# Stick attention in a two-block transformer: the suffix sums in split form, with the softplus divided into a high and a low part

## The chip, the cores and the metric

One core of a Trainium2 chip runs the whole program in one launch. Its engines work side by side and meet at semaphores: TensorE (PE, matrix products; its weight loads are listed apart, as PEld), VectorE (DVE), ScalarE (ACT), GpSimd (POOL) and SyncE (SP, which issues the weight transfers). The metric is the device time of one execution, in microseconds (us).

## The reference, cut to what matters

The program runs a first block (pooling, stick-breaking attention, memory attention) and a second of two layers. The change lies in the stick-breaking attention of the first block: 8 heads of 64 features on 512 positions, in 4 query blocks of 128.

```python
z = jnp.einsum('bqhd,bkhd->bhqk', qb, kb).astype(jnp.float32) * scale
mask = s_idx[None, :] < t_idx[:, None]
log_beta = jax.nn.log_sigmoid(z)
log_1m_beta = jnp.where(mask, jax.nn.log_sigmoid(-z), 0.0)
cum = jnp.cumsum(log_1m_beta, axis=-1)
log_a = log_beta + cum[..., -1:] - cum
a = jnp.where(mask, jnp.exp(log_a), 0.0)
outs.append(jnp.einsum('bhqk,bkhd->bqhd', a.astype(v.dtype), vb))
```

With softplus(z) = -log_sigmoid(-z), a query's log weight on a key is z minus the sum of the softplus over that key and all later keys below the query: a suffix sum along the keys.

## The kernel before, in words

Features lie on partitions, the 512 positions along the free axis. A float32 product runs on TensorE as two passes. Most products here avoid that: an operand is divided into a high part, rounded to the type fp32r, and a low part, what is left; `three` (L335) adds three products of fp32r parts, each in one pass. A weight tile (128 x 1024, 24 such triples for 8 blocks of rows) comes by DMA into one of 5 slots; ScalarE writes its high part (`hi_to`, L299), VectorE its low part (`lo_to`, L306), four tiles ahead of TensorE's use. SyncE loads a slot again once TensorE has finished the tile that was in it.

The first block's input projection has 24 such tiles (`in1`). Tiles 10 to 21 are the values, keys and queries of the four pairs of heads, in that order for each pair; the last two are the memory attention's queries. VectorE brings a finished tile from PSUM to its home in `p1` (`take`, L1435). A pair p is then worked off as follows; f is 13 + 3p.

- TensorE: scores of both heads (`stick_scores`), by blocks of keys, in six units (three blocks of columns, 384, 384 and 512 wide, times two heads); tiles f and f + 1; the suffix sums (`stick_suffix`, L1152); tile f + 2; the turn of the next pair's values; the weighted values (`stick_values`).
- For each unit, softplus goes VectorE (`lowest`, min with 30), ScalarE (`softplus`, Exp and Ln), VectorE (`highest`, max), GpSimd (`mask`, zero above the diagonal). The result is `sp`, in float32.
- `stick_suffix` adds to the scores, in PSUM, the product of a matrix of -1 (all ones, or a triangle on the diagonal block) with the `sp` of each later key block. For one head these are products on 128; 256, 128; 384, 256, 128; 512, 384, 256, 128 columns: ten, so 20 for a pair, over 5120 columns.
- ScalarE takes the exponential of each unit (`weights`), GpSimd masks it, and TensorE forms the values from it.

After the last pair come the memory attention's keys and values (`mem_kv`, four tiles on 256 columns) and the output projection. The order on each engine is written out by hand in `one_pe`, `one_act`, `one_dve` and `one_pool`; waits on semaphores tie them, and each engine takes its own list from top to bottom.

Of the kernel before, what the change touches and what calls it, by code (L numbers as in the profile page):

```python
# [7 lines left out]
ALU = mybir.AluOpType  # L8
# [99 lines left out]
IN1_ORDER = ([POOL_V, POOL_V + 1] + GATES + [first + p for p in range(PAIRS) for first in (SB_V, SB_K, SB_Q)]  # L108
             + [MEM_Q, MEM_Q + 1])
IN1_AT = {tile: t for t, tile in enumerate(IN1_ORDER)}  # L110
IN1_HOME = {tile: n for n, tile in enumerate(GATES + IN1_ORDER[10:16] + [POOL_V, POOL_V + 1] + IN1_ORDER[16:24])}
STICK_FROM = 13
IN2_ORDER = ([first + p for p in range(PAIRS) for first in (NA_Q, NA_K, NA_V)]
             + [first + p for p in range(PAIRS) for first in (RET_K, RET_Q, RET_V)]
# [33 lines left out]
def build(nc, dr, ctx, start):  # L148
    sems = {}

    def sem(name):
        if name not in sems:
            sems[name] = ctx.enter_context(nc.semaphore(name))
        return sems[name]

    def at(name, shape, kb, dt=F32):
        return nc.alloc_sbuf_tensor_at(name, shape, dt, offset=start + int(kb * KB))
# [99 lines left out]
    mix_hi = at("mix_hi", [P, KT, S], ST + 16, F32R)  # L257
    mix_lo = at("mix_lo", [P, KT, S], ST + 32, F32R)
    sp = at("sp", [P, 2, 1280], ST + 48)
    aw = at("aw", [P, 2, 1280], ST + 68)  # L260
    pooled = at("pooled", [P, S], ST + 58)
    psum_s = at("psum_s", [P, 2, S], ST + 60)
# [32 lines left out]
    def hi_to(act, q):  # L295
        for q in range(split_to["hi"], min(q + 1, len(SLOTS))):
            act.wait_ge(w_load[q % RING], 16 * (q // RING + 1))
            w = slot_width(q)
            nc.scalar.activation(w_hi[:, q % RING, 0:w], raw[:, q % RING, 0:w], ACT.Copy).then_inc(hi_done, 1)  # L299
            split_to["hi"] = q + 1  # L300

    def lo_to(dve, q):
        for q in range(split_to["lo"], min(q + 1, len(SLOTS))):
            dve.wait_ge(hi_done, q + 1)
            w = slot_width(q)
            nc.vector.tensor_tensor(w_lo[:, q % RING, 0:w], raw[:, q % RING, 0:w], w_hi[:, q % RING, 0:w].bitcast(F32),  # L306
                                    ALU.subtract).then_inc(lo_done, 1)
            split_to["lo"] = q + 1
# [4 lines left out]
    def split_ahead(name, t):  # L313
        if name == "in2":
            return PLAN[name]["slot0"] + (8 + t // 2 if t < 8 else t + AHEAD)
        return PLAN[name]["slot0"] + max(min(t, 5) + 8, t + AHEAD) if name in SUMS else last_slot(name, t) + AHEAD
# [7 lines left out]
    def tile_gone(eng, name, t):  # L324
        eng.wait_ge(evac, EVAC[name, t])
# [765 lines left out]
    z_done, na_done, e_done, sp_done, spm_done = sem("z_done"), sem("na_done"), sem("e_done"), sem("sp_done"), sem("spm_done")  # L1091
    la_done, a_done, am_done, y_done, y_read = sem("la_done"), sem("a_done"), sem("am_done"), sem("y_done"), sem("y_read")
    mixhi, mixlo = sem("mixhi"), sem("mixlo")

    msq_done, mms_done, mln_done, mn_done = sem("msq_done"), sem("mms_done"), sem("mln_done"), sem("mn_done")
    mh_done, mvp, mvc, ms_rdy = sem("mh_done"), sem("mvp"), sem("mvc"), sem("ms_rdy")
# [10 lines left out]
    def key_block(buf, e, j, width=None):  # L1107
        return buf[:, e, SPCOL[j]:SPCOL[j] + (KW[j] if width is None else width)]

    def span(buf, e, b):  # L1110
        return buf[:, e, ZCOL[b]:ZCOL[b] + ZW[b]]
# [4 lines left out]
    def zkeys(j, e):  # L1116
        home, col = {3: (6, 256), 2: (6, 0), 1: (4, 0), 0: (2, 0)}[j]
        return bank[home + e][:, col:col + KW[j]]
# [31 lines left out]
                        mm.then_inc(z_done, 1)  # L1150

    def stick_suffix(pe, p):  # L1152
        for b, js in enumerate(((3, 2), (1,), (0,))):
            for e in range(2):
                pe.wait_ge(spm_done, ZU * p + 2 * b + e + 1)
                for j in js:
                    for jj in range(j, TT):
                        mm = nc.tensor.matmul(zkeys(j, e)[:, (jj - j) * P:KW[j]], C["neg_tri"] if jj == j else C["neg_ones"],  # L1158
                                              key_block(sp, e, jj), start=False, stop=jj == TT - 1, skip_group_check=True)
                mm.then_inc(la_done, 1)  # L1160

    def stick_values(pe, p):
# [139 lines left out]
    def one_act(act):  # L1302
        def softplus(p, n):
            u = ZU * p + n
            z = span(sp, n % 2, n // 2)
            act.wait_ge(na_done, u + 1)
            nc.scalar.activation(z, z, ACT.Exp).then_inc(e_done, 1)
            act.wait_ge(e_done, 2 * u + 1)
            nc.scalar.activation(z, z, ACT.Ln, bias=1.0).then_inc(e_done, 1)

        def weights(p, n):
            act.wait_ge(la_done, ZU * p + n + 1)
            if p:
                act.wait_ge(y_done, p)
            nc.scalar.activation(span(aw, n % 2, n // 2), zblock(n // 2, n % 2), ACT.Exp).then_inc(a_done, 1)
# [70 lines left out]
        turned_v(0)  # L1386
        for p in range(PAIRS):
            f = STICK_FROM + 3 * p
            for n in range(4):
                softplus(p, n)  # L1390
            hi_to(act, split_ahead("in1", f))
            softplus(p, 4)
            softplus(p, 5)
            hi_to(act, split_ahead("in1", f + 1))
            if p == PAIRS - 1:
                square(0)
                square(1)
            for n in range(ZU):
                weights(p, n)
            if p + 1 < PAIRS:  # L1400
                hi_to(act, split_ahead("in1", f + 2))
                turned_v(p + 1)
# [29 lines left out]
    def one_dve(dve):  # L1432
# [10 lines left out]
        def tile(t):  # L1443
            lo_to(dve, split_ahead("in1", t))
            take(t)
# [12 lines left out]
        def lowest(p, n):  # L1458
            dve.wait_ge(z_done, ZU * p + n + 1)
            if p:  # L1460
                dve.wait_ge(la_done, ZU * p)
            nc.vector.tensor_scalar(span(sp, n % 2, n // 2), zblock(n // 2, n % 2), 30.0, None, ALU.min).then_inc(na_done, 1)

        def highest(p, n):
            u = ZU * p + n
            dve.wait_ge(e_done, 2 * u + 2)
            z = span(sp, n % 2, n // 2)
            nc.vector.tensor_tensor(z, zblock(n // 2, n % 2), z, ALU.max).then_inc(sp_done, 1)

        def gate(p):  # L1470
            dve.wait_ge(y_done, p + 1)
            nc.vector.tensor_tensor(P1(SB_G + p), bank[2][:, :], P1(SB_G + p), ALU.mult).then_inc(y_read, 1)
# [58 lines left out]
        for p in range(PAIRS):  # L1531
            f = STICK_FROM + 3 * p
            for n in range(ZU):
                lowest(p, n)
            for n in range(4):
                highest(p, n)
            tile(f)
            highest(p, 4)
            highest(p, 5)
            tile(f + 1)  # L1540
            if p + 1 < PAIRS:
                tile(f + 2)
            else:
                kv_tile(0)
                norm(0)
                kv_tile(1)
                norm(1)
                kv_tile(2)
                kv_tile(3)
            if p == 0:  # L1550
                pool_gate()
            if p == PAIRS - 1:
                low(0)
                low(1)
                norm(2)
                norm(3)
            gate(p)
# [23 lines left out]
        low(7)  # L1581

    def one_pool(pool):
        tile_gone(pool, "in1", 1)
        pool.wait_ge(poolc_load, 16)
        for t in range(2):
            u, cur, w = P1(POOL_V + t), P1(POOL_V + t), 1
            lo_stop = 2 if t == 0 else 8
            for stage in range(2 if t == 0 else 4):
                nxt = psum_s[:, stage % 2, :]  # L1590
                link("pool", pool, nc.gpsimd.tensor_copy(nxt[:, 0:w], cur[:, 0:w]))
                link("pool", pool, nc.gpsimd.tensor_tensor(nxt[:, w:S], cur[:, w:S], cur[:, 0:S - w], ALU.add))
                w *= 2
                cur = nxt
                if w == lo_stop:
                    link("pool", pool, nc.gpsimd.tensor_tensor(pooled[0:DH, :], cur[0:DH, :], invc[0:DH, t, :], ALU.mult))
            link("pool", pool, nc.gpsimd.tensor_tensor(pooled[DH:P, :], cur[DH:P, :], invc[DH:P, t, :], ALU.mult))
            nc.gpsimd.tensor_tensor(u, pooled[:, :], u, ALU.subtract).then_inc(pooled_done, 1)

        def mask(buf, n, done, count, out):  # L1600
            e, b = n % 2, n // 2
            pool.wait_ge(done, count)
            for j in ((2, 3), (1,), (0,))[b]:
                diag = key_block(buf, e, j, P)
                sel_ = nc.gpsimd.affine_select(out=diag, in_=diag, compare_op=ALU.is_gt, fill=0.0, base=0, pattern=[[1, P]],
                                               channel_multiplier=-1)
            sel_.then_inc(out, 1)

        for p in range(PAIRS):
            for n in range(ZU):  # L1610
                mask(sp, n, sp_done, ZU * p + n + 1, spm_done)
            for n in range(ZU):
                mask(aw, n, a_done, ZU * p + n + 1, am_done)
# [842 lines left out]
```

## Time and profile before

| what | before |
|---|---|
| time, median of 3 runs | 1865.22 us (1862.23 to 1865.87) |
| profiled execution | 1862.75 us, its span 1861.0 us |
| TensorE busy | 1753.3 us, 94% of the span |
| VectorE, ScalarE, GpSimd busy | 1152.9, 773.2, 174.5 us |
| mean granted clock of TensorE | 0.976 |
| stretch of the four pairs | about 93 to 210 us from the span's start |

Times in rows are us from the start of the span; ns stands where a mean of one instruction is given. A matrix product's length in a row holds its way through the array as well, so products overlap: the spacing of starts, not the length, tells what one costs in a stream.

### The profile page before, as it was taken

The numbers are of one execution on the slowest core, as the hardware profiler recorded it, in microseconds if no ns is written. First come the engines' busy times: TensorE is split into PE (matmuls) and PEld (weight loads), VectorE is DVE, ScalarE is ACT, GpSimd is POOL, SyncE is SP. The second block draws the span as 40 slices with busy tenths as digits, with TensorE's granted clock in tenths as the row PEclk, the third lists the DMA queues.
The fourth block names the chain that finished last, engine by engine and source line by source line (L and its number), as shares of the span: only waits on it lengthen the run. The fifth ranks groups of instructions, "written<-read, shape, count | busy, mean of one in ns | idle before, by whom it ended". The sixth has DMA issues, their size and how long they took to land.

```text
span 1861.0 us, 20637 instructions
## 1 busy us (share of the span) xinstructions
PE 1753.3 (94%) x8194; PEld 1374.1 (74%) x8194; DVE 1152.9 (62%) x1553; ACT 773.2 (42%) x1302; POOL 174.5 (9%) x199
## 2 busy tenths in 40 slices
PE   7999989899998999999989999999889899999996
PEld 5777757677666888888867786776668688888884
DVE  4553644775766688663356998566674568766333
ACT  4443543452234454443233453654563345444220
POOL 0311000230000011110000000211120001111000
PEclk9999999999998999999989999999989999999998
DMA  5211201421112222233322222001103222322331
GB/s 210 82 55 56 70 26 66 146 79 57 57 46 91 94 99 98 95 98 101 93 77 85 80 91 68 35 24 46 35 1 113 68 102 91 102 94 96 94 100 59
DMA packets 42751, 147.86 MB, mean 79 GB/s; under 512 B 5152, under 2 KB 6304, under 8 KB 42528
## 3 DMA queue, kind: packets, MB, share of 16 engines
q1 hardware_dynamic: 39168, 138.43, 22.2%
q10 hardware_dynamic: 3488, 8.12, 1.2%
q8 instruction: 65, 1.06, 0.2%
q14 instruction: 30, 0.25, 0.0%
HBM read 144.44 MB, written 2.10 MB: 79 GB/s over the span
## 4 chain that ended last, share of the span: by engine, by line
PE 79%; DVE 13%; ACT 6%; issue 2%; DMA 1%; ACTq 0%; DVEq 0%
PE bank L339 22%; PE bank L340 22%; PE bank L341 22%; DVE cv L1775 4%; DVE w_lo L306 2%; PE bank L1158 2%; PE bank L1876 1%; ACT em L1976 1%; ACT w_hi L299 1%; PE bank L674 1%; PE bank L687 1%; DVE bank L504 1%; PE bank L1837 1%; PE bank L1858 1%; PE bank L1166 1%
## 5 line engine op out<-in xcount | busy, mean ns | idle before, releaser
L339 PE MATMUL bank<-a_hi,w_hi 128*128 128x512 f32 x1504 | 609.6, 405 | 40.2 <-DVE a_lo L404 28.0
L306 DVE TENSOR_TENSOR w_lo<-raw,w_hi 128x1024 fp32r<-128x1024 f32 (+1 forms) x264 | 336.7, 1278 | 457.7 <-ACT w_hi L299 457.4
L340 PE MATMUL bank<-a_lo,w_hi 128*128 128x512 f32 x1504 | 591.7, 393 | 0.0
L341 PE MATMUL bank<-a_hi,w_lo 128*128 128x512 f32 x1504 | 591.5, 393 | 0.0
L299 ACT ACTIVATE w_hi<-raw 128x1024 fp32r<-128x1024 f32 (+1 forms) x264 | 274.4, 1043 | 401.6 <-DMA raw<-in_w_down 143.2
L339 PEld LDWEIGHTS bank<-a_hi,w_hi 128*128 128x128 f32 x1504 | 286.7, 191 | 123.1 <-issue 38.7
L340 PEld LDWEIGHTS bank<-a_lo,w_hi 128*128 128x128 f32 x1504 | 286.5, 190 | 65.4 <-issue 7.2
L341 PEld LDWEIGHTS bank<-a_hi,w_lo 128*128 128x128 f32 x1504 | 285.8, 190 | 61.1
L1036 ACT ACTIVATE u<-bank,par 128x512 f32<-128x512 f32 x88 | 68.6, 780 | 176.7 <-DVE bank L504 176.7
L339 PE MATMUL bank<-g_hi,w_hi 128*128 128x512 f32 x352 | 136.9, 389 | 0.0
L340 PE MATMUL bank<-g_lo,w_hi 128*128 128x512 f32 x352 | 136.9, 389 | 0.0
L341 PE MATMUL bank<-g_hi,w_lo 128*128 128x512 f32 x352 | 136.9, 389 | 0.0
L1079 POOL TENSOR_TENSOR gv<-u 128x512 f32<-128x512 f32 x44 | 57.4, 1305 | 575.5 <-DVE u L1055 575.5
L1976 ACT ACTIVATE em<-bank,lbias 128x128 f32<-128x128 f32 x256 | 70.9, 391 | 30.8 <-PE bank L1859 30.6
L2112 DVE TENSOR_TENSOR em<-em,gmat 128x512 f32<-128x512 f32 x64 | 48.7, 773 | 46.6 <-ACT em L1976 46.5
L339 PEld LDWEIGHTS bank<-g_hi,w_hi 128*128 128x128 f32 x352 | 66.1, 188 | 13.8
L340 PEld LDWEIGHTS bank<-g_lo,w_hi 128*128 128x128 f32 x352 | 66.1, 188 | 13.7
L341 PEld LDWEIGHTS bank<-g_hi,w_lo 128*128 128x128 f32 x352 | 66.1, 188 | 13.7
L1775 DVE SCALAR_TENSOR_TENSOR cv<-bank,par,cv 128x510 f32<-128x510 f32 (+1 forms) x96 | 71.7, 748 | 2.5
L1055 DVE SCALAR_TENSOR_TENSOR u<-bank,par,u 128x511 f32<-128x511 f32 x88 | 66.0, 750 | 3.1
L1052 DVE SCALAR_TENSOR_TENSOR u<-bank,par,u 128x511 f32<-128x511 f32 x88 | 65.2, 740 | 0.0
L504 DVE TENSOR_TENSOR bank<-bank,nrm_u 128x512 f32<-128x512 f32 x88 | 60.9, 692 | 1.0 <-PE bank L341 1.0
(347 smaller groups left out, 2032.3 us busy)
## 6 DMA issues: line engine op xcount, KB each, us to landing
raw<-in_w_up SPq DMA_DIRECT2D x88, 512.0 KB, 3.5
raw<-in_w_in SPq DMA_DIRECT2D x52, 512.0 KB, 3.5
raw<-in_w_out SPq DMA_DIRECT2D x32, 512.0 KB, 3.5
raw<-in_w_down SPq DMA_DIRECT2D x32, 512.0 KB, 3.4
raw<-in_w_xbc SPq DMA_DIRECT2D x24, 512.0 KB, 3.5
raw<-in_w_z SPq DMA_DIRECT2D x16, 512.0 KB, 3.4
raw<-in_w_down SPq DMA_DIRECT2D x16, 384.0 KB, 3.0
x<-in_xT ACTq DMA_DIRECT2D x4, 512.0 KB, 7.5
```

Source lines behind the costliest of these rows:

```text
L299: nc.scalar.activation(w_hi[:, q % RING, 0:w], raw[:, q % RING, 0:w], ACT.Copy).then_inc(hi_done, 1)
L306: nc.vector.tensor_tensor(w_lo[:, q % RING, 0:w], raw[:, q % RING, 0:w], w_hi[:, q % RING, 0:w].bitcast(F32), ALU.subtract).then_inc(lo_do ...
L339: nc.tensor.matmul(out, wh, rhs_hi[:, k, :], start=k == first, stop=False)
L340: nc.tensor.matmul(out, wh, rhs_lo[:, k, :], start=False, stop=False)
L341: return nc.tensor.matmul(out, wl, rhs_hi[:, k, :], start=False, stop=stop)
L504: nc.vector.tensor_tensor(tile_bank(name, t)[:, :], tile_bank(name, t)[:, :], r, ALU.mult).then_inc(scaled, 1)
L1036: nc.scalar.activation(u[:, t % 4, :], tile_bank(name, t)[:, :], ACT.Identity, scale=pcol(f"ffn_w{layer}", 3 * t + 1), bias=pcol(f"ffn_b{l ...
L1052: nc.vector.scalar_tensor_tensor(out=ut[:, 1:S], in0=pt_[:, 0:S - 1], scalar=pcol(w, 3 * t), in1=ut[:, 1:S], op0=ALU.mult, op1=ALU.add).th ...
L1055: nc.vector.scalar_tensor_tensor(out=ut[:, 0:S - 1], in0=pt_[:, 1:S], scalar=pcol(w, 3 * t + 2), in1=ut[:, 0:S - 1], op0=ALU.mult, op1=ALU ...
L1079: nc.gpsimd.tensor_tensor(gv[:, i % 2, :], u[:, 2 * i % 4, :], u[:, 2 * i % 4 + 1, :], ALU.mult).then_inc(prod, 1)
L1775: nc.vector.scalar_tensor_tensor(out=dst, in0=tile_bank("xbc", tile)[:, a + by:b + by], scalar=pcol("conv_w", 5 * tile + tap), in1=dst, op ...
L1976: e = nc.scalar.activation(em[:, n % 4, c * P:(c + 1) * P], bank[4 + n % 2][:, c * P:(c + 1) * P], ACT.Exp, bias=lbias[:, c, d, h:h + 1])
```

## The change

The softplus of each unit, after its mask, is copied by ScalarE into `sp_hi` (fp32r; new `high_sp`), and VectorE writes the rest over the original, as fp32r (`sp_lo`; new `low_sp`). `stick_suffix` forms two fp32r products in place of one float32 product; the matrices of -1 are brought to fp32r once at the start, by two copies on GpSimd. On ScalarE the two weight splits of a pair move behind all six units of softplus and their high parts; on VectorE all six `highest` come together, `take(f)` stands among the low parts, and its weight split behind them. Room for the new buffers comes from `p1`: the tiles of pairs 2 and 3 now lie where those of pairs 0 and 1 lay.

```diff
+IN1_HOME.update({tile: 8 + n for n, tile in enumerate(IN1_ORDER[16:22])})
...
+    sp_lo = at("sp_lo", [P, 2, 1280], ST + 48, F32R)
+    sp_hi = at("sp_hi", [P, 2, 1280], ST + 32, F32R)
+    tri_r = at("tri_r", [P, 2, P], ST + 42, F32R)
...
     def stick_suffix(pe, p):
+        if p == 0:
+            pe.wait_ge(tri_ready, 1)
...
-                pe.wait_ge(spm_done, ZU * p + 2 * b + e + 1)
+                pe.wait_ge(sp_low, ZU * p + 2 * b + e + 1)
                 for j in js:
                     for jj in range(j, TT):
-                        mm = nc.tensor.matmul(zkeys(j, e)[:, (jj - j) * P:KW[j]], C["neg_tri"] if jj == j else C["neg_ones"],
-                                              key_block(sp, e, jj), start=False, stop=jj == TT - 1, skip_group_check=True)
+                        below = tri_r[:, 0 if jj == j else 1, :]
+                        out = zkeys(j, e)[:, (jj - j) * P:KW[j]]
+                        nc.tensor.matmul(out, below, key_block(sp_hi, e, jj), start=False, stop=False, skip_group_check=True)
+                        mm = nc.tensor.matmul(out, below, key_block(sp_lo, e, jj), start=False, stop=jj == TT - 1, skip_group_check=True)
...
+        def high_sp(p, n):
+            act.wait_ge(spm_done, ZU * p + n + 1)
+            nc.scalar.activation(span(sp_hi, n % 2, n // 2), span(sp, n % 2, n // 2), ACT.Copy).then_inc(sp_high, 1)
...
-            for n in range(4):
+            for n in range(ZU):
                 softplus(p, n)
+            for n in range(ZU):
+                high_sp(p, n)
             hi_to(act, split_ahead("in1", f))
-            softplus(p, 4)
-            softplus(p, 5)
             hi_to(act, split_ahead("in1", f + 1))
...
+        def low_sp(p, n):
+            dve.wait_ge(sp_high, ZU * p + n + 1)
+            nc.vector.tensor_tensor(span(sp_lo, n % 2, n // 2), span(sp, n % 2, n // 2), span(sp_hi, n % 2, n // 2).bitcast(F32),
+                                    ALU.subtract).then_inc(sp_low, 1)
...
+            for n in range(ZU):
+                highest(p, n)
             for n in range(4):
-                highest(p, n)
-            tile(f)
-            highest(p, 4)
-            highest(p, 5)
+                low_sp(p, n)
+            take(f)
+            low_sp(p, 4)
+            low_sp(p, 5)
+            lo_to(dve, split_ahead("in1", f))
             tile(f + 1)
...
+        pool.wait_ge(cst_load, 16)
+        nc.gpsimd.tensor_copy(tri_r[:, 0, :], C["neg_tri"])
+        nc.gpsimd.tensor_copy(tri_r[:, 1, :], C["neg_ones"]).then_inc(tri_ready, 1)
```

On TensorE, the first products of a pair's suffix sums, before (`cst` holds the matrices of -1):

```order
L1158 MATMUL bank<-sp,cst 128x128
L1158 MATMUL bank<-sp,cst 128x256
L1158 MATMUL bank<-sp,cst 128x128 x2
L1158 MATMUL bank<-sp,cst 128x256
L1158 MATMUL bank<-sp,cst 128x128
```

and now:

```order
L1168 MATMUL bank<-sp_hi,tri_r 128x128
L1169 MATMUL bank<-sp_lo,tri_r 128x128
L1168 MATMUL bank<-sp_hi,tri_r 128x256
L1169 MATMUL bank<-sp_lo,tri_r 128x256
L1168 MATMUL bank<-sp_hi,tri_r 128x128
L1169 MATMUL bank<-sp_lo,tri_r 128x128
```

Each product of two passes has become two products, with the same matrix of -1 loaded for each.

On VectorE, one pair from its first softplus unit to tile f + 1, before (L306 is a weight split, L1441 a tile taken to its home `p`):

```order
L1462 TENSOR_SCALAR sp<-bank 128x384 x4
L1462 TENSOR_SCALAR sp<-bank 128x512 x2
L1468 TENSOR_TENSOR sp<-bank,sp 128x384 x4
L306 TENSOR_TENSOR w_lo<-raw,w_hi 128x1024
L1441 TENSOR_TENSOR p_136<-bank,nrm_122 128x512
L1468 TENSOR_TENSOR sp<-bank,sp 128x512 x2
L306 TENSOR_TENSOR w_lo<-raw,w_hi 128x1024
L1441 TENSOR_TENSOR p_136<-bank,nrm_122 128x512
```

and now:

```order
L1476 TENSOR_SCALAR sp<-bank 128x384 x4
L1476 TENSOR_SCALAR sp<-bank 128x512 x2
L1482 TENSOR_TENSOR sp<-bank,sp 128x384 x4
L1482 TENSOR_TENSOR sp<-bank,sp 128x512 x2
L1486 TENSOR_TENSOR sp_lo<-sp,sp_hi 128x384 x4
L1455 TENSOR_TENSOR p_136<-bank,nrm_122 128x512
L1486 TENSOR_TENSOR sp_lo<-sp,sp_hi 128x512 x2
L311 TENSOR_TENSOR w_lo<-raw,w_hi 128x1024 x2
L1455 TENSOR_TENSOR p_136<-bank,nrm_122 128x512
```

Six low parts have come in, tile f is taken between the fourth and the fifth of them, and both weight splits stand behind the sixth.

## Rows read from the trace of the kernel before

**Rows 1.** The page: busy time of TensorE; the chain that ended last, by engine

```profile
PE 1753.3 (94%) x8194; PEld 1374.1 (74%) x8194; DVE 1152.9 (62%) x1553; ACT 773.2 (42%) x1302; POOL 174.5 (9%) x199
...
PE 79%; DVE 13%; ACT 6%; issue 2%; DMA 1%; ACTq 0%; DVEq 0%
```

**Rows 2.** Stretches: two weight tiles, then the suffix sums of pair 1

```profile
core 0: us, PE busy (x) PEld busy (x) DVE busy (x) ACT busy (x) POOL busy (x), PEclk, DMA share, GB/s
...
128.00:139.10 11.10, 11.10 (x51) 9.20 (x50) 7.62 (x13) 7.39 (x13) 2.15 (x8) 1.00 0.15 48
139.20:147.80 8.60, 8.60 (x41) 6.28 (x40) 0.89 (x2) 2.56 (x5) 1.95 (x7) 1.00 0.19 61
```

**Rows 3.** Chain of waits: suffix sums (L1158), first and last pair; scores of pair 2

```profile
107.11 8.67 PE bank L1158 x40
...
156.03 2.36 PE bank L1147 x16
...
199.84 8.67 PE bank L1158 x40
```

**Rows 4.** Timeline, TensorE, split products on 512 columns (start, length)

```profile
148.13 0.39 PE L341 MATMUL bank<-a_hi,w_lo 128*128 128x512 f32 x1
...
152.90 0.40 PE L341 MATMUL bank<-a_hi,w_lo 128*128 128x512 f32 x1
```

**Rows 5.** Timeline, TensorE, split products on 256 columns

```profile
210.18 0.28 PE L340 MATMUL bank<-mem_lo,w_hi 128*128 128x256 f32 x1
...
212.69 0.28 PE L340 MATMUL bank<-mem_lo,w_hi 128*128 128x256 f32 x1
```

**Rows 6.** Groups by form: suffix products, weight loads of 128 and 64 columns

```profile
L1158 PEld LDWEIGHTS bank<-sp,cst 128*128 128x128 f32 x160 | 26.0, 191 | 9.6 <-issue 3.8
...
L1158 PE MATMUL bank<-sp,cst 128*128 128x128 f32 x64 | 11.6, 274 | 0.0
...
L1158 PE MATMUL bank<-sp,cst 128*128 128x512 f32 x16 | 8.2, 594 | 0.0
...
L637 PEld LDWEIGHTS bank<-npt,vna 128*64 128x64 f32 x128 | 6.8, 136 | 2.8 <-issue 2.8
```

**Rows 7.** One line's instructions: weight loads of 32 columns

```profile
L1677 PEld LDWEIGHTS bank<-tri,da x32: 106/110/110, 1066.9 to 1067.6; 128*32 128x32 f32 x32
```

**Rows 8.** Timeline, ScalarE, pair 1

```profile
127.73 0.52 ACT L1309 ACTIVATE sp<-sp 128x384 f32<-128x384 f32 x1
128.16 0.51 ACT L1307 ACTIVATE sp<-sp 128x384 f32<-128x384 f32 x1
...
131.07 1.04 ACT L299 ACTIVATE w_hi<-raw 128x1024 fp32r<-128x1024 f32 x1
132.02 0.62 ACT L1307 ACTIVATE sp<-sp 128x512 f32<-128x512 f32 x1
...
137.18 1.06 ACT L299 ACTIVATE w_hi<-raw 128x1024 fp32r<-128x1024 f32 x1 [2.69 <-DMA raw<-in_w_in]
```

**Rows 9.** Timeline, VectorE, pair 1

```profile
129.64 2.12 DVE L1468 TENSOR_TENSOR sp<-bank,sp 128x384 f32<-128x384 f32 x4
...
133.76 0.69 DVE L1441 TENSOR_TENSOR p<-bank,nrm 128x512 f32<-128x512 f32 x1 [0.39 <-PE bank L341]
134.37 1.28 DVE L1468 TENSOR_TENSOR sp<-bank,sp 128x512 f32<-128x512 f32 x2
...
139.41 0.69 DVE L1441 TENSOR_TENSOR p<-bank,nrm 128x512 f32<-128x512 f32 x1
```

**Rows 10.** Timeline, GpSimd, pair 1

```profile
135.71 0.29 POOL L1605 TENSOR_SCALAR_AFFINE_SELECT sp<-sp 128x128 f32<-128x128 f32 x1 [0.30 <-DVE sp L1468]
```

**Rows 11.** Timeline, ScalarE, a high part of the mixed tiles

```profile
227.11 1.14 ACT L1347 ACTIVATE mix_hi<-p 128x512 fp32r<-128x512 f32 x2
```

**Rows 12.** Timeline, VectorE, low parts of the mixed tiles

```profile
225.78 1.29 DVE L1493 TENSOR_TENSOR mix_lo<-p,mix_hi 128x512 fp32r<-128x512 f32 x2
```

**Rows 13.** Timeline, ScalarE, the last pair

```profile
198.14 1.06 ACT L299 ACTIVATE w_hi<-raw 128x1024 fp32r<-128x1024 f32 x1 [2.98 <-DMA raw<-in_w_mem_kv]
...
201.09 0.63 ACT L1325 ACTIVATE msq<-p 128x512 f32<-128x512 f32 x1 [0.53 <-DVE p L1441]
```

More of the change, by code:

```diff
@@ L110 @@
 IN1_AT = {tile: t for t, tile in enumerate(IN1_ORDER)}
-IN1_HOME = {tile: n for n, tile in enumerate(GATES + IN1_ORDER[10:16] + [POOL_V, POOL_V + 1] + IN1_ORDER[16:24])}
+IN1_HOME = {tile: n for n, tile in enumerate(GATES + IN1_ORDER[10:16] + [POOL_V, POOL_V + 1])}
+IN1_HOME.update({tile: 8 + n for n, tile in enumerate(IN1_ORDER[16:22])})
+IN1_HOME.update({tile: 22 + n for n, tile in enumerate(IN1_ORDER[22:24])})
 STICK_FROM = 13
@@ L1093, in build @@
     mixhi, mixlo = sem("mixhi"), sem("mixlo")
+    sp_high, sp_low, tri_ready = sem("sp_high"), sem("sp_low"), sem("tri_ready")
     msq_done, mms_done, mln_done, mn_done = sem("msq_done"), sem("mms_done"), sem("mln_done"), sem("mn_done")
```

## The prediction

> **What bounds the kernel now.** I read the page first. TensorE is busy for 94% of the span and makes up 79% of the chain that ended last [rows 1]: work taken from TensorE counts, work put on another engine counts only where TensorE comes to wait for it. Then the stretches of the four pairs: during two weight tiles (128.0 to 139.1 us) and during the suffix sums behind them (139.2 to 147.8 us) TensorE is busy all the time, at a granted clock of 1.00, that is 2.4 GHz [rows 2]. The chain of waits shows the suffix sums as a block of their own: 40 passes in 8.67 us, with the same 8.67 in each of the four pairs [rows 3], so 34.7 us in all. VectorE is idle for 7.7 of 8.6 us there and ScalarE for 6.0 [rows 2]. So this stage is set by TensorE, and the question is what one fp32r product costs there and whether the longer way to the low parts stays hidden.
>
> **TensorE: the suffix sums.** Before, 20 products a pair run as 40 passes. A pass grows by (594 - 274) / 384 = 0.833 ns per column [rows 6], two clocks at 2.4 GHz, so a product costs four: 5120 columns x 4 / 2.4 GHz = 8.53 us, which the 8.67 us meet with 3.4 ns to spare per pass. After, there are 40 fp32r products a pair: 16 on 128 columns, 12 on 256, 8 on 384 and 4 on 512.
>
> Their price comes from the spacing of the split products that the kernel has already. On 512 columns 21 starts take 152.90 - 148.13 = 4.77 us, 227 ns each [rows 4]; on 256 columns 21 take 212.69 - 210.18 = 2.51 us, 120 ns each [rows 5]. That is one clock per column plus some 13 ns each time, and it gives 173 ns for 384 columns. So the three wide kinds cost 12 x 0.120 + 8 x 0.173 + 4 x 0.227 = 3.73 us a pair.
>
> No row shows an fp32r product on 128 columns, and 16 of the 40 are such. The bounds:
> - Low end: the line through the two widths holds on, 66 ns. 16 x 0.066 = 1.05; the pair costs 4.78 and saves 8.67 - 4.78 = 3.89 us.
> - High end: narrow ones run at the float32 rate, four clocks per column, so 8.67 us / 5120 x 128 = 217 ns. 16 x 0.217 = 3.47; the pair costs 7.20 and saves 1.47 us. The high and the low part then cost twice what the one float32 product did, and the wide ones must pay for it.
> - Between: the weight load sets the pace. Each product loads its matrix of -1 anew, also the second with the same one (160 loads for 160 passes [rows 6]). A load lasts 191 ns with 128 columns, 136 with 64 [rows 6], 110 with 32 [rows 7]: 0.83 ns per column upon a fixed part of some 83 ns. If loads overlap in the fixed part alone, one on 128 columns takes 107 ns of its own, and 53 ns of product can't cover it. With the 13 ns above that is 120 ns, just the spacing at 256 columns. 16 x 0.120 = 1.91; the pair costs 5.64 and saves 3.03 us.
>
> I take the last: it lies nearest to a row, the 256-column spacing, and no row shows fp32r products closer together than that. Four pairs: 4 x 3.03 = 12.1 us.
>
> The Trainium skill (TensorE: Matmul & The Clock Gate, Back-to-back issue gap) gives another price: about 81 ns per product for a sustained stream of loads and products on 128 columns. By it the pair would cost 3.73 + 16 x 0.081 = 5.03 us and the four would save 14.6. The same section gives 131 ns for 512 columns, where the rows here have 227, so I don't lean on it. Another section of that page (Fast Weight Load) says that a load of 128 weights in a type other than FP32 is done in four parallel chunks; that would take the load out of the way and give my low end. The fp32r loads of this trace are as long as the float32 ones, which speaks against it.
>
> **The longer way to the low parts.** In pair 1 the suffix sums start at 139.16. What happens before, with the new order:
> - ScalarE. Exp and Ln of units 4 and 5 start at 132.02 behind a weight split of 0.95 us that started at 131.07 [rows 8]. The split is now behind them, so they run from 131.07 to about 133.4. Then six high parts: 384 columns at the spacing of 0.43 us (127.73 to 128.16) [rows 8], 512 at 0.52 (a copy to fp32r, two in 1.14 us [rows 11]): 4 x 0.43 + 2 x 0.52 = 2.8 us, to 136.2. The masks that they wait for take 0.29 us each on GpSimd [rows 10] and come one by one, the last at about 134.5.
> - VectorE. Max of units 0 to 3 is done at 131.8 as now; 4 and 5 follow at 132.4 and 133.5, when their logarithms come, to 134.1. Low parts: 0.53 us on 384 columns (four max operations in 2.12 [rows 9]), 0.65 on 512 [rows 12]. The first can start at 134.1, and 0 to 3 end near 136.3, each just behind its high part. Tile f is then taken (0.69 us; its products ended at 133.76 [rows 9]), and low parts 4 and 5 end near 138.2.
> - Need. Low part 0 is due at 139.16 and there at 134.7: 4 us to spare. Low part 5 belongs to the last 1.28 of the 5.64 us, so it is due at 143.5 and there at 138.2: 5 us. The cover is tiles f and f + 1, 11.1 us of TensorE [rows 2]; without it all 6 us of high and low parts would lie open in each pair.
>
> The moved splits and tiles cost nothing. The second split waits for its DMA until 137.18 anyway [rows 8]; the first now ends at 137.2. They are for tiles f + 4 and f + 5, more than 16 us ahead of TensorE, and SyncE's next load waits for TensorE to finish a tile, not for a split. Tile f + 1 is taken at about 140.6 instead of 139.41 [rows 9]; its first reader is the next pair's scores, at 156.03 [rows 3]. Tile f + 2 needs the bank of f, free at 137. In the last pair ScalarE's squares wait for tile 23 (201.09 [rows 13]), which two splits on VectorE now delay by about 0.5 us; the exponentials start behind them, at about 202.2, the fourth ends near 204, and TensorE needs it when its sums end, at 199.84 + 5.64 = 205.5: hidden. The two copies of constants at the start of GpSimd's list precede a wait for tile 1. The shared homes add no wait: pairs 0 and 1 have been read before tiles 16 to 21 are taken.
>
> Behind the sums, TensorE does tile f + 2 (24 x 0.227 = 5.4 us) before it needs the last masked weight, an exponential and a mask behind the sums, some 1 us. The memory stage behind pair 3 hangs on TensorE's own tiles and moves along as a whole.
>
> **Sum.** 1862.75 - 12.1 = 1850.7 us on the profiled execution. That execution lies 2.5 us below the median of the runs shown, from which the sum gives 1853.1. I forecast 1852, between them.
>
> **Rivals.**
> - A, narrow products run on the line: 4 x 3.89 = 15.6 us less, 1847 to 1850. For it: one clock per column at both widths seen. Against it: loads of 107 ns.
> - C, narrow products run at the float32 rate: 4 x 1.47 = 5.9 us less, 1857 to 1859. For it: no fp32r product of this kernel is under 256 columns, so nothing excludes it. Against it: fp32r is a single pass in every row, and nothing in one looks at its width.
> - D, the change does what it says on TensorE, but the gain is spent again: values that wait for the last exponential, or the memory stage's own chain of transfers and splits. It would show as waits of about 3 us behind the sums of each pair, and give 1861 to 1865. Against it: the 5.4 us of cover.
> - E, slower: the low parts come late. The place is VectorE's low part 5, behind four hand-offs (VectorE, GpSimd, ScalarE, VectorE) and tile f. Ready until 143.5 it costs nothing; at 146.5 it has eaten the gain; from there each us costs 4 us in total. Even with no overlap of high and low parts at all (134.5 + 2.8 + 3.4 + 0.6) it comes at 141.3. If it came at 148.5, the time would be 1862.75 + 4 x 2 = 1871. For it: each engine's list is strict, so one late unit holds all behind it.
>
> **How the numbers follow.** B (my forecast) 0.42, A 0.20, C 0.26, D 0.07, E 0.05. This measurement can tell about 0.2%, 3.7 us, from no change. A and B are faster by more than that, C in 8 of 10 runs of such a size (5.9 less the scatter of about 3 us), D is no change, E slower: faster 0.83, same 0.12, slower 0.05. The range goes from the lowest run shown with A's gain (1862.2 - 15.6 = 1846.6) to the highest with C's (1865.9 - 5.9 = 1860): 1846 to 1861 leaves D and E out.
>
> **What would show it.** The blocks of suffix products in the chain of waits: 5.6 us each for my forecast, 4.8 for A, 7.2 for C. The spacing of narrow products: 120, 66 or 217 ns. No wait of TensorE on the low parts, and tiles f and f + 1 still 11.1 us. The forecast falls if TensorE waits for VectorE's low parts, if the blocks shrink but the starts of scores of successive pairs don't move closer by the same amount, or if the wide products cost more than in the weight tiles.

## The result, and the profile after

| what | before | after |
|---|---|---|
| time, median of 4 runs | 1863.99 us (1862.23 to 1865.87) | 1849.72 us (1847.18 to 1851.10) |
| profiled execution, its span | 1862.75, 1861.0 us | 1849.3, 1847.6 us |
| TensorE busy | 1753.3 us | 1741.0 us |
| VectorE, ScalarE, GpSimd busy | 1152.9, 773.2, 174.5 us | 1166.9, 784.0, 176.5 us |
| mean granted clock of TensorE | 0.976 | 0.976 |

The ratio of the times is 0.9923 (0.9908 to 0.9938): the change takes 11.6 to 17.1 us, most likely 14.3. The profiled executions stand 13.4 us apart. TensorE is busy 12.3 us less; the three other engines have 26.8 us more to do, and the clock is the same. The page of the kernel after, its busy row and its chain by engine, to be held against [rows 1]:

```profile
PE 1741.0 (94%) x8194; PEld 1371.2 (74%) x8194; DVE 1166.9 (63%) x1577; ACT 784.0 (42%) x1326; POOL 176.5 (10%) x201
...
PE 79%; DVE 13%; ACT 5%; issue 2%; DMA 1%; ACTq 0%; DVEq 0%
```

The count of TensorE instructions is the same, since the 160 passes of 80 float32 products have become 160 fp32r products. The bound is the same too: TensorE still makes 79% of the chain.

Where the 13.4 us lie is read from the starts of the scores. The chain of waits gives them and the start of the memory attention's sums, which end the four pairs. Before (the third pair's start stands in [rows 3]):

```profile
93.56 2.43 PE bank L1147 x16
...
125.69 2.36 PE bank L1147 x16
...
186.38 2.36 PE bank L1147 x16
...
208.51 1.72 PE bank L1182 x4
```

and after:

```profile
93.69 2.43 PE bank L1153 x16
...
122.70 2.36 PE bank L1153 x16
...
149.92 2.36 PE bank L1153 x16
...
177.14 2.36 PE bank L1153 x16
...
196.09 1.77 PE bank L1192 x4
```

The pairs lasted 32.13, 30.34, 30.35 and 22.13 us; they now last 29.01, 27.22, 27.22 and 18.95. Each is 3.12 to 3.18 us shorter, and together that is 12.55 us. Ahead of the pairs 0.13 us were lost, which is scatter: in other executions of the kernel after the first scores start at 93.05 (e6) and 93.22 us (e9). Behind them the last pair's values lie, which show the remaining difference. Their row in the chains of the kernel before, of the kernel after, and of the kernel after in a later execution (e9, below):

```profile
226.58 3.81 PE bank L1166 x16
```

```profile
214.02 2.30 PE bank L1176 x16
```

```profile
214.00 3.51 PE bank L1176 x16
```

The same 16 products ran at a granted clock of 0.58 before, of 1.00 in the first execution after, and of 0.66 in e9. The kernel after shows both lengths, so these 1.5 us are no work of the change; of them 0.8 is left at the end of the span (13.4 us there, 12.56 at the start of these products). What the change itself gives in the profile is the 12.55 us.

Now the block of suffix products. TensorE's timeline of the kernel after, pair 0 (start, length; L1168 forms the high product, L1169 the low one, L344 begins tile f + 2):

```profile
107.07 0.22 PE L1168 MATMUL bank<-sp_hi,tri_r 128*128 128x128 f32 x1
107.13 0.28 PE L1169 MATMUL bank<-sp_lo,tri_r 128*128 128x128 f32 x1
107.24 0.33 PE L1168 MATMUL bank<-sp_hi,tri_r 128*128 128x256 f32 x1
107.41 0.28 PE L1169 MATMUL bank<-sp_lo,tri_r 128*128 128x256 f32 x1
107.53 0.22 PE L1168 MATMUL bank<-sp_hi,tri_r 128*128 128x128 f32 x1
...
112.55 0.45 PE L344 MATMUL bank<-a_hi,w_hi 128*128 128x512 f32 x1
```

The block lasts 112.55 - 107.07 = 5.48 us; in pair 1 it is 5.49 (136.00 to 141.49, and the same by the chain), where the chain before had 8.67 [rows 3]. Three spacings matter: a narrow high product behind a wide one to its low one 60 ns, a narrow low product to the next 110 ns, and the wide high product behind a narrow one 170 ns to its partner, while the next wide one takes the usual 120. Beside it the weight loads (PEld) of the same stretch:

```profile
107.07 0.19 PEld L1169 LDWEIGHTS bank<-sp_lo,tri_r 128*128 128x128 f32 x1
107.18 0.19 PEld L1168 LDWEIGHTS bank<-sp_hi,tri_r 128*128 128x128 f32 x1
107.29 0.19 PEld L1169 LDWEIGHTS bank<-sp_lo,tri_r 128*128 128x128 f32 x1
```

Loads start 110 ns apart, each 190 ns long, and no two of the block start closer together than some 100. 60 + 110 + 50 ns is twice 110: a narrow pair pays for two loads, part of it in the product behind it. With the wide kinds at 3.73 us, as forecast, 16 narrow products share 5.49 - 3.73 = 1.76 us, 110 ns each.

The longer way to the low parts, pair 1. VectorE (L1482 max, L1486 low part, L1455 tile f, L311 weight split), against [rows 9]:

```profile
130.58 0.69 DVE L1482 TENSOR_TENSOR sp<-bank,sp 128x512 f32<-128x512 f32 x1 [0.49 <-ACT sp L1319]
131.18 2.05 DVE L1486 TENSOR_TENSOR sp_lo<-sp,sp_hi 128x384 fp32r<-128x384 f32 x4
133.16 0.68 DVE L1455 TENSOR_TENSOR p<-bank,nrm 128x512 f32<-128x512 f32 x1
133.76 1.28 DVE L1486 TENSOR_TENSOR sp_lo<-sp,sp_hi 128x512 fp32r<-128x512 f32 x2
134.96 2.35 DVE L311 TENSOR_TENSOR w_lo<-raw,w_hi 128x1024 fp32r<-128x1024 f32 x2
```

and ScalarE (L1323 high part, L304 weight split), against [rows 8]:

```profile
130.45 2.79 ACT L1323 ACTIVATE sp_hi<-sp 128x384 fp32r<-128x384 f32 x6
133.15 2.16 ACT L304 ACTIVATE w_hi<-raw 128x1024 fp32r<-128x1024 f32 x2
```

The last low part ends at 135.04, ahead of the whole block, which starts at 136.00. Its own products start 1.27 us before the block ends at 141.49: 5 us to spare. The first is there at about 131.7, 4 us early. TensorE waits for no low part in any pair. The two tiles ahead of the block, and the block, by the chain's bounds (columns as in [rows 2]):

```profile
125.06:136.16 11.10, 11.10 (x51) 9.21 (x51) 9.90 (x19) 10.04 (x19) 2.41 (x8) 1.00 0.13 48
136.16:141.65 5.49, 5.49 (x42) 5.32 (x41) 1.75 (x3) 2.57 (x5) 1.95 (x7) 1.00 0.30 96
```

The tiles take 11.10 us as before [rows 2], without a gap on TensorE. In the block weight loads are busy nearly all the time, where it was 6.28 of 8.60 us [rows 2].

The last pair on ScalarE (L1339 squares, L1329 exponentials), against [rows 13]:

```profile
192.38 0.63 ACT L1339 ACTIVATE msq<-p 128x512 f32<-128x512 f32 x1 [1.05 <-DVE p L1455]
192.92 1.61 ACT L1329 ACTIVATE aw<-bank 128x384 f32<-128x384 f32 x4
```

The square waits 1.05 us for tile 23, and the fourth exponential behind it ends at 194.53, 1.6 us ahead of the memory sums that need it (196.09).

### The profile page after: what moved, and what is told of

It reads as the page before. It is cut to its first block, busy times and chain, and to the rows that moved or that the text cites. A ratio compares the mean times of both kernels' runs of the same rounds, so it can differ in the third digit from the quotient of the medians.

```text
span 1847.6 us, 20688 instructions
## 1 busy us (share of the span) xinstructions
PE 1741.0 (94%) x8194; PEld 1371.2 (74%) x8194; DVE 1166.9 (63%) x1577; ACT 784.0 (42%) x1326; POOL 176.5 (10%) x201
## 4 chain that ended last, share of the span: by engine, by line
PE 79%; DVE 13%; ACT 5%; issue 2%; DMA 1%; ACTq 0%; DVEq 0%
PE bank L344 22%; PE bank L346 22%; PE bank L345 22%; DVE cv L1800 4%; DVE w_lo L311 2%; PE bank L1901 1%; ACT em L2001 1%; ACT w_hi L304 1%; PE bank L679 1%; PE bank L692 1%; DVE bank L509 1%; PE bank L1862 1%; PE bank L1883 1%; PE bank L1169 1%; PE bank L1168 1%
## 5 line engine op out<-in xcount | busy, mean ns | idle before, releaser
L344 PE MATMUL bank<-a_hi,w_hi 128*128 128x512 f32 x1504 | 610.0, 406 | 39.1 <-DVE a_lo L409 28.2
L311 DVE TENSOR_TENSOR w_lo<-raw,w_hi 128x1024 fp32r<-128x1024 f32 (+1 forms) x264 | 337.4, 1281 | 429.3 <-ACT w_hi L304 428.9
L304 ACT ACTIVATE w_hi<-raw 128x1024 fp32r<-128x1024 f32 (+1 forms) x264 | 274.5, 1043 | 392.4 <-DMA raw<-in_w_down 143.3
L344 PEld LDWEIGHTS bank<-a_hi,w_hi 128*128 128x128 f32 x1504 | 286.9, 191 | 121.5 <-issue 36.7
L344 PE MATMUL bank<-g_hi,w_hi 128*128 128x512 f32 x352 | 136.9, 389 | 0.0
L344 PEld LDWEIGHTS bank<-g_hi,w_hi 128*128 128x128 f32 x352 | 66.1, 188 | 13.8
```

The costliest lines, as they stand in the source:

```text
L344: nc.tensor.matmul(out, wh, rhs_hi[:, k, :], start=k == first, stop=False)
```

## The experiments

The theory: a narrow product is set by the load of its 128 x 128 matrix, 110 ns; everything else hangs on that block alone, because the low parts come early. The rivals: a floor in the product itself (its width, or that two neighbours add to the same columns), a gain that comes from the new order of splits and tiles, and a cover that was never needed.

**e1, half the load.** The matrices keep 64 of their 128 columns; the sums of the other 64 keys of each block are left out.

```diff
-                        below = tri_r[:, 0 if jj == j else 1, :]
-                        out = zkeys(j, e)[:, (jj - j) * P:KW[j]]
+                        below = tri_r[:, 0 if jj == j else 1, 0:DH]
+                        out = zkeys(j, e)[0:DH, (jj - j) * P:KW[j]]
```

> The changed kernel with only the first 64 columns of each matrix of -1: each load has 64 columns in place of 128, each product fills 64 partitions, and its streamed widths stay as they are (the suffix sums of the other 64 keys of each block are left out). Theory, the load sets the pace of narrow products (loads in the changed kernel start no closer than 110 ns, a block of 40 products takes 5.48 us): a load of 64 columns needs half of the part that grows with the columns, 53 ns, and narrow products come at about 66 ns; a block takes 3.73 + 16 x 0.066 = 4.8 us, about 2.7 us less in the whole time. Rival 1, a product of the split form on 128 columns costs what one on 256 does, whatever is loaded: the block stays at 5.4 to 5.5 us. Rival 2, the second product of a pair waits for the first because both add to the same columns: 5.4 to 5.5 us too.

Pair 1 on TensorE:

```profile
135.31 0.22 PE L1168 MATMUL bank<-sp_hi,tri_r 128*64 128x128 f32 x1
135.37 0.22 PE L1169 MATMUL bank<-sp_lo,tri_r 128*64 128x128 f32 x1
135.43 0.28 PE L1168 MATMUL bank<-sp_hi,tri_r 128*64 128x256 f32 x1
135.55 0.28 PE L1169 MATMUL bank<-sp_lo,tri_r 128*64 128x256 f32 x1
...
139.99 0.45 PE L344 MATMUL bank<-a_hi,w_hi 128*128 128x512 f32 x1
```

The block is 4.68 us. Columns streamed, operand types and count are the same; the load is shorter (135 ns, starts 60 ns apart), and each product fills half the partitions. Narrow products come every 60 ns, and the delay of the wide one behind them is gone. That the halved output does it is unlikely: in the changed kernel too, with all 128 partitions, a narrow product behind a wide one is followed after 60 ns (107.07 to 107.13 above). So the load sets the pace, and no floor in the product itself shows down to 60 ns. The two products of a pair still add to the same columns one right behind the other, so this answers rival 2 as well. Its one time, 1847.88 us, is too few runs to tell the block's 0.8 us per pair; in the trace the stretch from the first scores to the memory sums is 99.17 us, 3.23 less than in the changed kernel.

**e4, neighbours apart.** Within a unit all high products first, then all low ones, so that the two products of a pair, which add to exactly the same columns, no longer follow each other.

```diff
-                for j in js:
-                    for jj in range(j, TT):
+                for part in (sp_hi, sp_lo):
+                    for j in js:
+                        for jj in range(j, TT):
...
```

> The changed kernel with, in each unit of the suffix sums, the products of all high parts first and then those of all low parts, so that two products that add to the same columns no longer follow each other. Theory, the loads set the pace of narrow products: the number of loads and products is the same, and the block stays at 5.4 to 5.6 us. Rival, two products that add to the same columns wait for each other: the block falls towards 4.8 us.

The first product of the block, of its third unit, and the tile that ends it:

```profile
135.53 0.45 PE L1169 MATMUL bank<-sp_hi,tri_r 128*128 128x128 f32 x3
...
136.84 0.56 PE L1169 MATMUL bank<-sp_hi,tri_r 128*128 128x384 f32 x3
...
141.05 0.45 PE L344 MATMUL bank<-a_hi,w_hi 128*128 128x512 f32 x1
```

The block takes 5.52 us, against 5.49; one run took 1850.2 us. The edit does less than its text says: products of one key block with successive later blocks add to columns that overlap (0 to 384, 128 to 384, 256 to 384), so in the four wider units neighbours still share columns. Only in the first two units do most neighbours lie apart (3 of 5 in each, where it was 1 of 5), and these take 1.31 us as in the changed kernel (107.07 to 108.38 in its pair 0). So e4 shows no cost of shared columns where it takes them away; that there is none down to 60 ns rests on e1.

**e7, narrow products whole again.** The 16 narrow fp32r products of a pair become 8 in float32, on the low part; the high part of those blocks is left out.

```diff
+                        if jj == TT - 1:
+                            mm = nc.tensor.matmul(out, C["neg_tri"] if jj == j else C["neg_ones"], key_block(sp_lo, e, jj).bitcast(F32),
+                                                  start=False, stop=True, skip_group_check=True)
+                            continue
```

> The changed kernel with the products on 128 columns back in the float32 form, one product of two passes for each pair of split ones (they read the low part alone, so the high part of these blocks is left out of the sums). Theory, the load makes a narrow split product cost 109 ns, so that a pair of them costs 218, as much as the float32 product did (217): the block stays at 5.4 to 5.6 us, and the split form gains on the wide products alone. Rival, narrow split products cost less than half of the float32 one: the block grows.

The first float32 product of the block (L1169, two passes), and the tile that ends it:

```profile
135.61 0.38 PE L1169 MATMUL bank<-sp_lo,cst 128*128 128x128 f32 x2
...
141.07 0.48 PE L344 MATMUL bank<-a_hi,w_hi 128*128 128x512 f32 x1
```

5.46 us against 5.49 (one run, 1852.00 us). On 128 columns two split products (2 x 110 ns) cost what one float32 product does (217 ns): all of the change's gain comes from the wide ones.

**e3, the old order.** The division of the softplus stays, the splits and tiles go back to their places.

```diff
-            for n in range(ZU):
+            for n in range(4):
                 softplus(p, n)
+            hi_to(act, split_ahead("in1", f))
+            softplus(p, 4)
+            softplus(p, 5)
             for n in range(ZU):
                 high_sp(p, n)
-            hi_to(act, split_ahead("in1", f))
...
+            for n in range(4):
+                highest(p, n)
+            tile(f)
+            highest(p, 4)
+            highest(p, 5)
             for n in range(ZU):
-                highest(p, n)
-            for n in range(4):
                 low_sp(p, n)
-            take(f)
-            low_sp(p, 4)
-            low_sp(p, 5)
-            lo_to(dve, split_ahead("in1", f))
```

> The changed kernel with the weight splits and tile f back in their old places on ScalarE and VectorE (behind the fourth unit of softplus), and all six low parts behind them: the split form alone, without the new order. Theory, the order costs and brings nothing, since the low parts were 4 to 5 us early: the last low part comes about 1 us later, the block of suffix sums stays at 5.5 us without a wait, and the time is that of the changed kernel within 2 us, 0.992 of the kernel before. Rival, the new order is a part of the gain: TensorE waits for low parts, 1 us a pair or more, 1854 us and above.

1850.31 us (1849.41 to 1851.66), 0.9936 (0.9919 to 0.9952) of before, within what the changed kernel itself shows. The block is 5.49 us and starts at 136.13. The six low parts end at 135.94 instead of 135.04, a us later, and still ahead of the block; TensorE waits for none of them. From the first scores to the memory sums the chain has 102.42 us, where the changed kernel has 102.40:

```profile
93.80 2.43 PE bank L1153 x16
...
196.22 1.77 PE bank L1192 x4
```

The moves of the change neither cost nor bring time.

**e2, no cover.** The suffix products stand straight behind the scores, tiles f and f + 1 behind them; VectorE takes tile f behind all six low parts.

```diff
             stick_scores(pe, p)
+            stick_suffix(pe, p)
             tile_pe(pe, "in1", f, a_hi, a_lo)
             tile_pe(pe, "in1", f + 1, a_hi, a_lo)
-            stick_suffix(pe, p)
...
```

> The changed kernel with the suffix sums straight behind the scores on TensorE, and tiles f and f + 1 behind them (tile f is taken behind all low parts on VectorE, since it comes later). Theory, the longer way to the low parts costs nothing only because two weight tiles cover it: in pair 1 the last low part would be there 9.3 us behind the end of the scores, its own products take 1.28 us more, and the sums alone 5.48, so TensorE waits about 5.1 us a pair, 20 us in all, some 1870 us; with a lower clock after the waits up to 1876. Rival, ScalarE, VectorE and GpSimd keep up with the sums unit by unit and the cover is not needed: 1850 us.

One run took 1891.98 us (the kernel before 1862.84 on the same chip): much slower, as expected, but 16 us beyond the range given. Its waits (us, times, longest), and the stretches of pair 1: the wait, the first half of the suffix products, the second (columns as in [rows 2]):

```profile
PE bank L1168 <- DVE sp_lo L1486: 27.2, 4, 7.1
```

```profile
134.00:141.10 7.10, 0.40 (x2) 0.00 (x0) 5.92 (x12) 6.91 (x16) 2.30 (x8) 0.84 0.00 1
141.11:145.60 4.49, 4.49 (x19) 4.49 (x20) 2.64 (x5) 2.39 (x4) 0.09 (x1) 0.50 0.00 0
145.90:148.80 2.90, 2.90 (x21) 2.73 (x20) 0.00 (x0) 0.00 (x0) 0.00 (x0) 1.00 0.00 0
```

Three terms were too small.

First, the wait, 6.7 us in pair 1 instead of 5.1. I had reckoned it from the last low part, but the first one sets it: VectorE's list has all six max operations ahead of it, and from there the six low parts come faster than their products:

```profile
140.50 3.25 DVE L1486 TENSOR_TENSOR sp_lo<-sp,sp_hi 128x384 fp32r<-128x384 f32 x6
```

Second, behind that wait the first half of the products runs at a granted clock of 0.50, that is 1.2 GHz, which makes the block 7.7 us (141.11 to 148.82) instead of 5.5; in the four pairs it is 7.7 to 8.8. The pair's start moves from 132.04 to 168.14, 36.1 us instead of 27.2, and 6.7 + 2.2 = 8.9 is that difference. The first and the third pair lose 9.5 us.

Third, the last pair loses 13.3 us, since tile 23 now ends behind the sums and the exponentials stand behind it: TensorE waits another 3.3 us for them at the memory sums. From the first scores to the memory sums it is 143.5 us, 41.1 more than in the changed kernel. Without the two tiles ahead of its products the change would have been a loss of 29 us against the kernel before.

**e5, fewer products.** What comes of paying by the load: VectorE adds the softplus of the later blocks first (`tail`, also divided in two), so that a block needs one product with the triangle and one with the matrix of all ones. 28 products a pair instead of 40, and 4 narrow pairs instead of 8.

```diff
-                    for jj in range(j, TT):
...
+                    terms = [(0, 0, key_block(sp_hi, e, j), key_block(sp_lo, e, j))]
+                    if j == 2:
+                        terms.append((1, P, key_block(sp_hi, e, 3), key_block(sp_lo, e, 3)))
+                    elif j < 2:
+                        c = slice(0, 256) if j == 1 else slice(256, 640)
+                        terms.append((1, P, tail_hi[:, e, c], tail_lo[:, e, c]))
...
```

> The changed kernel with fewer products: VectorE adds the softplus of the later key blocks up before it is divided (GpSimd copies the part without a sum), so that one product with the matrix of ones takes the place of two for the second and of three for the first key block. A pair has 28 products in place of 40: 8 on 128 columns, 8 on 256, 8 on 384 and 4 on 512. Theory, products set the stage: a block takes 8 x 0.109 + 8 x 0.120 + 8 x 0.173 + 4 x 0.227 = 4.1 us in place of 5.48, 5.4 us less in all, 0.989 to 0.990 of the kernel before, about 1844.5. The added work (3 us a pair on VectorE, 1.4 on ScalarE, 1.2 on GpSimd) stays under the cover, with the last low part some 1 us ahead of its need. Rival, the longer way now comes too late, and TensorE waits for the divided sums or the last low part: the block stays at 5 us or more, 1849 us.

> The changed kernel once more, as the measure for the kernels beside it: 0.992 of the kernel before, 1848 to 1851 us.

1847.93 us (1846.67 to 1849.28); the changed kernel (e6) took 1850.57 (1850.41 to 1851.79) on the same chip. The block is 4.17 us, as worked out from the load. But of the 5.4 us expected only 2.6 arrive, 2.7 in the trace (99.66 us from the first scores to the memory sums, where the changed kernel has 102.40). The last pair shows where the rest went: TensorE's one long wait in the pairs, ScalarE's work ahead of it (L1354 the memory queries' squares, L1344 the exponentials), and VectorE's (L1474 a tile taken, L314 the splits):

```profile
PE bank L1203 <- ACT aw L1344: 2.6, 1, 2.6
```

```profile
190.98 0.63 ACT L1354 ACTIVATE msq<-p 128x512 f32<-128x512 f32 x1 [2.23 <-DVE p L1474]
191.51 2.59 ACT L1344 ACTIVATE aw<-bank 128x384 f32<-128x384 f32 x6
```

```profile
187.39 0.68 DVE L1474 TENSOR_TENSOR p<-bank,nrm 128x512 f32<-128x512 f32 x1
187.99 2.35 DVE L314 TENSOR_TENSOR w_lo<-raw,w_hi 128x1024 fp32r<-128x1024 f32 x2
190.26 0.68 DVE L1474 TENSOR_TENSOR p<-bank,nrm 128x512 f32<-128x512 f32 x1
```

Read from the bottom: tile 23 is taken behind two weight splits, the second square waits 2.23 us for it, the exponentials stand behind that square, and the memory sums on TensorE wait for the fourth of them.

**e8, e5 with another end.** In the last pair tile 23 is taken ahead of both splits, and the squares stand behind the fourth exponential.

```diff
-            if p == PAIRS - 1:
-                square(0)
-                square(1)
             for n in range(ZU):
                 weights(p, n)
+                if p == PAIRS - 1 and n == 3:
+                    square(0)
+                    square(1)
...
+            if p == PAIRS - 1:
+                take(f + 1)
+                lo_to(dve, split_ahead("in1", f + 1))
+            else:
...
```

> The kernel with added tails, and in the last pair another order: VectorE takes tile 23 ahead of the two weight splits, and ScalarE forms the squares behind the fourth exponential instead of ahead of the first. In the kernel with added tails the blocks took 4.17 us, but TensorE then waited 2.6 us at the memory sums behind the last pair for ScalarE's exponentials, which stood behind the squares and these behind tile 23. Theory, that wait took back 1.3 us of the gain: without it the stretch from the first scores to the memory sums, 102.40 us in the changed kernel and 99.66 with added tails, falls to 97.1 to 97.4, and the time is 5 us below the changed kernel's on the same chip, 0.997 of it. Rival, the wait only moves: to the squares (TensorE waits for the exponentials' engine at the memory sums as long as before), or the memory stage's own chain takes it; the time stays 2.6 us below.

> The changed kernel, as the measure for the kernel beside it: 0.992 to 0.995 of the kernel before, 1848 to 1851 us.

1844.80 us (1843.11 to 1844.92), 0.9908 (0.9893 to 0.9923) of before; the changed kernel (e9) took 1850.73 (1849.21 to 1851.58) on the same chip. The wait is gone: TensorE goes from the sums to the memory sums without one.

```profile
92.85 2.43 PE bank L1157 x16
...
189.93 1.72 PE bank L1203 x4
```

From the first scores to the memory sums it is 97.08 us, where the changed kernel has 102.40: 5.3 of the 5.9 us. Against e5's 99.66 it is 2.6 less, so the wait had cost its whole length and not the 1.3 us that the expectation names. It is the fastest version here.

## Why the prediction was right

- **The bound.** TensorE, and the block of suffix products as its own stage: each pair shrank by what its block lost (8.67 - 5.49 = 3.18 us in the block, 3.12 to 3.18 in the pair; the first product of tile f + 2 takes 0.28 instead of 0.23 us behind the last narrow pair, which gives back 0.05).
- **The wide products.** Forecast at 3.73 us a pair from the spacing in the weight tiles. e1, where no load is in the way, has 115 ns on 256 columns and 235 on 512, and the whole block at 4.68 us against 4.78 on the line through the two widths. On 512 columns that is 8 ns more than the 227 of the weight tiles, for which I name no cause, and on 256 columns 5 less; with 176 ns on 384 columns the sum is 3.73 again. Held in the sum.
- **The narrow products.** The mechanism (the load sets the pace) was right and is shown by e1. The price was mis-sized: 120 ns forecast, 110 measured. The 13 ns by which products exceed one clock per column, which I added to the 107 ns of the load, are not paid there; that the sum then met the spacing at 256 columns, my ground for choosing it, was a coincidence. This is the 0.16 us by which the block, 5.48 us, beats the 5.64, and it makes the saving 12.55 us instead of 12.1. Rival A (66 ns) and rival C (217 ns) fall. By the 81 ns of the Trainium skill (TensorE: Matmul & The Clock Gate, Back-to-back issue gap) the block would have been 5.03 us; this trace doesn't agree, and the measured 5.48 decides.
- **The longer way.** Forecast 4 us to spare for the first low part and 5 for the last; the trace has 4 and 5. Absolute times lie some 3 us earlier, as pair 0 is shorter. e2 shows that rival E was a matter of place: without the cover a pair loses 8.9 to 9.5 us and the last one 13.3, not the 6 named, since the first low part sets the wait and the slow clock comes on top.
- **The moved splits and tiles.** Forecast at nothing; e3 agrees. The last pair's delay of the squares, called hidden, is hidden: the 1.6 us that the fourth exponential had left are what e5 used up.
- **Rival D** (the gain spent again) didn't come about, but e5 is such a case: a saving half spent in the last pair.
- **The time.** 1852 us was put between two sums whose starting times lie 2.5 us apart; that the median came within 2.3 us of it says less than the block does, 0.16 us off.

What stays open: the 14.3 us between the medians against the 12.55 in the trace lies inside the interval, so I name no cause for the rest.

## What to carry to other kernels

Before dividing a float32 product into fp32r products, hold the width of each against its weight load: on 128 columns two split products (2 x 110 ns) cost as much as the one they replace, and the gain comes from the wide ones; adding operands first, so that there are fewer products, still pays there (e5's block, with 8 narrow and 4 other products fewer, is 1.3 us shorter). Hand-offs to idle engines are free while TensorE has other work in front of the products, and dear (8.9 us and more a pair here) where it has none. When a stage is shortened, look at its last round, where the order of the other engines differs: half of e5's gain waited there behind two splits that could come later.

## What the runs showed of the hardware

- Loads of 128 x 128 fp32r matrices start 110 ns apart at the closest steady pace, though each is 190 ns long; with 64 columns 60 ns apart, 135 long. A load that is late shows twice: in the spacing of the narrow products themselves, and in the wide product behind a narrow pair, which is followed after 170 ns instead of 120 (256 columns); with loads of 64 columns both are gone.
- TensorE that sat idle for 6.7 us (e2) came back at a granted clock of 0.50, and the narrow low products of the block then took 0.21 us to the next one instead of 0.11; the second half of the same block ran at 1.00 again. Behind a wait of 2.5 us and four products, the last pair's 16 values took 2.30 us at a granted clock of 1.00 in one execution and 3.51 us at 0.66 in another of the same kernel.
